# Rotation tables of 64 cosines and 64 sines made ahead of the block loop, and 28 casts moved to steps 24 to 63

## The diff under test

The table of a token shrinks from 384 values to 64 cosines and 64 sines. VectorE makes one angle per frequency instead of two, ScalarE takes its sine, its absolute value and from that the cosine. All 5 chunks (8 own blocks, then 4 x 16 blocks) are made before the first step of stage B; their positions and frequencies are loaded first. The gains are multiplied in by the head normalisation, now six operations on 128 columns instead of one on 768. The rotations subtract in one half and add in the other, with one or two more instructions each. In the loop a table is loaded once per four steps. Casts 0 to 27 begin in steps 24 to 63.

```diff
-TABW = 384
+TABW = 128
-    TC = 4
-    NCH = (NS + NT) // TC
+    TC = 16
+    NCH = 1 + NT // TC
@@ b_sp
-        for t, s_ in ((identf, ident_d), (invf, invf_d), (offs, offs_d), (gmixT, gmixT_d), (gmix, gmix_d)):
-            sp.dma_start(out=t[:], in_=s_[:, :]).then_inc(d_cb, 16)
...
+        sp.dma_start(out=invf[:], in_=invf_d[:, :]).then_inc(d_ca, 16)
+        sp.dma_start(out=pos_i[:, 0:NS], in_=posT_own[:, :]).then_inc(d_ca, 16)
+        sp.dma_start(out=pos_i[:, NS:NS + NT], in_=posT_all[:, :]).then_inc(d_ca, 16)
...
         load(0)
+        for t, s_ in ((identf, ident_d), (gmix, gmix_d), (gmixT, gmixT_d), (gq, gq_d), (gk, gk_d)):
+            sp.dma_start(out=t[:], in_=s_[:, :]).then_inc(d_cb, 16)
         load(1)
+        for c in range(1, NCH):
+            store_tab(c)
@@ b_act
         def sines(c):
-            ac.wait_ge(v_tr, 8 * c + 8)
-            if c >= 2:
-                ac.wait_ge(g_T, 5 * (c - 1))
-            ac.activation(out=cs[c % 2][:], in_=ag[:], func=AF.Sin).then_inc(a_sin, 1)
...
+            ac.activation(out=dst[:, 0:nt, 64:128], in_=ag[:, 0:nt, :], func=AF.Sin).then_inc(a_sin, 1)
+            ac.activation(out=dst[:, 0:nt, 0:64], in_=ag[:, 0:nt, :], func=AF.Abs).then_inc(a_sin, 1)
+            ac.wait_ge(a_sin, 3 * c + 2)
+            ac.activation(out=dst[:, 0:nt, 0:64], in_=dst[:, 0:nt, 0:64], func=AF.Sin, bias=HALF_PI, scale=-1.0).then_inc(a_sin, 1)
...
         ac.preload_act_table_set("trig_and_small")
-        for c in range(NS // TC):
+        for c in range(NCH):
             sines(c)
         ac.preload_act_table_set("natural_log_exp_and_others")
...
-            if n < NB:
-                if chunks_after[n]:
-                    ac.preload_act_table_set("trig_and_small")
-                    for c in chunks_after[n]:
-                        sines(c)
-                    ac.preload_act_table_set("natural_log_exp_and_others")
@@ b_dve
-        for c in range(NS // TC):
+        for c in range(NCH):
             angles(c)
...
-            if n < NB:
-                for c in chunks_after[n]:
-                    angles(c)
@@ heads, in stage B and in the loop (s_kf, gk)
-            dv.tensor_tensor(out=Qsb[b][:], in0=Qsb[b][:], in1=b_hf[:, g, :].unsqueeze(2).to_broadcast([128, 6, 128]), op=ALU.mult).then_inc(v_bf, 1)
+            for h in range(6):
+                m = dv.scalar_tensor_tensor(out=Qsb[b][:, h, :], in0=Qsb[b][:, h, :], scalar=b_hf[:, g, h:h + 1], in1=gq[:], op0=ALU.mult, op1=ALU.mult)
+            m.then_inc(v_bf, 1)
@@ b_pool
-            for c in chunks_after[n]:
-                factors(c)
@@ ac_sp
-                    if 2 <= n + 1 < NT:
-                        load_tab(n + 1)
+                    if n % 4 == 2 and 2 <= n // 4 + 1 < NT // 4:
+                        load_tab(n // 4 + 1)
@@ ac_pool, the rotation of a key block
-            gp.tensor_tensor(out=kr[b][:], in0=K[:], in1=k2[:], op=ALU.add).then_inc(g_kr, 1)
+            gp.tensor_tensor(out=kr[b][:, :, 0:64], in0=K[:, :, 0:64], in1=k2[:, :, 0:64], op=ALU.subtract).then_inc(g_kr, 1)
+            gp.tensor_tensor(out=kr[b][:, :, 64:128], in0=K[:, :, 64:128], in1=k2[:, :, 64:128], op=ALU.add).then_inc(g_kr, 1)
...
-            for i in range(CAST_C * n // NT, CAST_C * min(n + 1, NT) // NT):
+            for i in range(CAST_C * max(n - 24, 0) // (NT - 24), CAST_C * max(min(n + 1, NT) - 24, 0) // (NT - 24)):
                 cast(gp, i)
```

More of the change, by code:

```diff
@@ L34 @@
 BCOLS = 1028
-TABW = 384
+TABW = 128
+HALF_PI = float(np.pi / 2)
 WGU = KC * 1024
@@ L94, in build @@
     ident_d = din("ident", [128, 128])
-    invf_d = din("invfT", [128, 128])
-    offs_d = din("offsT", [128, 128])
+    invf_d = din("invfT", [128, 64])
     tailmask_d = din("tailmask", [128, 1024])
@@ L166, in build @@
     sgn = sb(stAC, "sgn", [128, NS, 4])
+    gk = sb(stAC, "gk", [128, 128])
     NB = NS + 1
-    TC = 4
-    NCH = (NS + NT) // TC
+    TC = 16
+    NCH = 1 + NT // TC
     stB = ExitStack()
@@ L175, in build @@
     gmix = sb(stB, "gmix", [128, D])
[L176 to L179, removed]
+    gq = sb(stB, "gq", [128, 128])
+    invf = sb(stB, "invf", [128, 64])
     pos_i = sb(stB, "pos_i", [128, NS + NT], I32)
     pos = sb(stB, "pos", [128, NS + NT])
[L182 to L187, removed]
+    ag = sb(stB, "ag", [128, TC, 64])
+    kf = sb(stB, "kf", [128, TC, 64])
+    ki32 = sb(stB, "ki32", [128, TC, 64], I32)
+    cs = [sb(stB, "cs%d" % i, [128, TC, TABW]) for i in range(2)]
+    cso = sb(stB, "cso", [128, NS, TABW])
     xt = [sb(stB, "xt%d" % i, [128, D]) for i in range(2)]
@@ L220, in sem_b @@
         return sems_b[-1]
+    d_ca = sem_b("d_ca")
     d_cb = sem_b("d_cb")
@@ L248, in build, with chunk @@
     a_sin = sem_b("a_sin")
[L249 to L253, removed]
+    def chunk(c):
+        return (0, NS) if c == 0 else (NS + (c - 1) * TC, TC)
     def b_sp(sp):
-        for t, s_ in ((identf, ident_d), (invf, invf_d), (offs, offs_d), (gmixT, gmixT_d), (gmix, gmix_d)):
-            sp.dma_start(out=t[:], in_=s_[:, :]).then_inc(d_cb, 16)
[L258 to L261, removed]
+        sp.dma_start(out=invf[:], in_=invf_d[:, :]).then_inc(d_ca, 16)
+        sp.dma_start(out=pos_i[:, 0:NS], in_=posT_own[:, :]).then_inc(d_ca, 16)
+        sp.dma_start(out=pos_i[:, NS:NS + NT], in_=posT_all[:, :]).then_inc(d_ca, 16)
         def load(g):
@@ L279, in store_tab @@
         def store_tab(c):
-            t0 = c * TC - NS
-            sp.wait_ge(g_T, 5 * (c + 1))
-            sp.dma_start(out=tab_scr[t0:t0 + TC].rearrange("t p c -> p t c"), in_=Tch[c % 2][:]).then_inc(d_tb[c % 2], 16)
+            sp.wait_ge(a_sin, 3 * c + 3)
+            sp.dma_start(out=tab_scr[:, (c - 1) * TC * TABW:c * TC * TABW], in_=cs[c % 2][:].rearrange("p t c -> p (t c)")).then_inc(d_tb[c % 2], 16)
         load(0)
+        for t, s_ in ((identf, ident_d), (gmix, gmix_d), (gmixT, gmixT_d), (gq, gq_d), (gk, gk_d)):
+            sp.dma_start(out=t[:], in_=s_[:, :]).then_inc(d_cb, 16)
         load(1)
+        for c in range(1, NCH):
+            store_tab(c)
         for n in range(NB + 1):
@@ L292, in b_sp @@
                 store_q(n - 1)
-            if n >= 1:
-                for c in chunks_after[n - 1]:
-                    store_tab(c)
         for b in range(2):
@@ L298, in b_sp @@
             sp.wait_ge(d_q[b], 32 * len(range(b, NS, 2)))
-            sp.wait_ge(d_tb[b], 16 * len([c for c in range(NS // TC, NCH) if c % 2 == b]))
+            sp.wait_ge(d_tb[b], 16 * len([c for c in range(1, NCH) if c % 2 == b]))
     def b_pool(gp):
@@ L307, in key_weights @@
             gp.dma_start(out=wst[k % 3][:], in_=w_a[:, k, :]).then_inc(d_wst[k % 3], 16)
[L309 to L327, removed]
         def rotate(g):
-            b, at = g % 2, 9 * g
-            T = Town[:, g, :]
+            b, at = g % 2, 11 * g
+            K, Q = Qsb[b], qif[b]
+            C, Sn = cso[:, g, 0:64], cso[:, g, 64:128]
+            C2, S2 = (x.rearrange("p (d a) -> p d a", a=2)[:, :, 0] for x in (C, Sn))
             gp.wait_ge(v_bf, g + 1)
@@ L337, in rotate @@
                 gp.wait_ge(t_qi, g - 1)
[L338 to L341, removed]
+            gp.tensor_tensor(out=q1[:].rearrange("p h (a d) -> p h a d", a=2), in0=K[:].rearrange("p h (a d) -> p h a d", a=2),
+                             in1=C.unsqueeze(1).unsqueeze(1).to_broadcast([128, 6, 2, 64]), op=ALU.mult).then_inc(g_qr, 1)
@@ L342, in rotate @@
+            gp.tensor_tensor(out=q2[:, :, 0:64], in0=K[:, :, 64:128], in1=Sn.unsqueeze(1).to_broadcast([128, 6, 64]), op=ALU.mult).then_inc(g_qr, 1)
+            gp.tensor_tensor(out=q2[:, :, 64:128], in0=K[:, :, 0:64], in1=Sn.unsqueeze(1).to_broadcast([128, 6, 64]), op=ALU.mult).then_inc(g_qr, 1)
             gp.wait_ge(g_qr, at + 3)
-            gp.tensor_tensor(out=qr[b][:], in0=q1[:], in1=q2[:], op=ALU.add).then_inc(g_qr, 1)
-            Q = qif[b]
+            gp.tensor_tensor(out=qr[b][:, :, 0:64], in0=q1[:, :, 0:64], in1=q2[:, :, 0:64], op=ALU.subtract).then_inc(g_qr, 1)
@@ L345, in rotate @@
+            gp.tensor_tensor(out=qr[b][:, :, 64:128], in0=q1[:, :, 64:128], in1=q2[:, :, 64:128], op=ALU.add).then_inc(g_qr, 1)
             gp.wait_ge(a_be, 4 * g + 4)
-            gp.tensor_tensor(out=qi1[:], in0=Q[:], in1=T[:, 256:320].unsqueeze(1).to_broadcast([128, 4, 64]), op=ALU.mult).then_inc(g_qr, 1)
-            gp.tensor_tensor(out=qi2[:, :, 0:32], in0=Q[:, :, 32:64], in1=T[:, 320:352].unsqueeze(1).to_broadcast([128, 4, 32]), op=ALU.mult).then_inc(g_qr, 1)
-            gp.tensor_tensor(out=qi2[:, :, 32:64], in0=Q[:, :, 0:32], in1=T[:, 352:384].unsqueeze(1).to_broadcast([128, 4, 32]), op=ALU.mult).then_inc(g_qr, 1)
@@ L349, in rotate @@
-            gp.wait_ge(g_qr, at + 7)
-            gp.tensor_tensor(out=qi1[:], in0=qi1[:], in1=qi2[:], op=ALU.add).then_inc(g_qr, 1)
+            gp.tensor_tensor(out=qi1[:].rearrange("p h (a d) -> p h a d", a=2), in0=Q[:].rearrange("p h (a d) -> p h a d", a=2),
```

(122 more changed lines are left out.)

11 lines of the change are left out of this document (4 added, 7 removed).

## What the kernel has to compute

```python
h = rms_norm(x, g_mix)
u_pool, q, k, v, qi, ki, wi, xq, gate_logits = split(h @ w_in)
def rotary(x, positions):               # d = 128 for q and k, 64 for qi and ki
    inv_freq = 10000 ** (-arange(0, d, 2) / d)
    cos, sin = cos(pos * inv_freq), sin(pos * inv_freq)
    return concat([x1 * cos - x2 * sin, x2 * cos + x1 * sin])
q  = rotary(rms_norm(q, q_norm_g), positions)      # 6 heads of 128
k  = rotary(rms_norm(k, k_norm_g), positions)
qi, ki = rotary(qi, positions), rotary(ki, positions)
attn = dsa_attention(q, k, v, qi, ki, wi, 256)     # index scores, top 256 keys, softmax
x = x + merged(pool(u_pool), attn, cross(xq, mem), gates) @ w_o
x = x + hierarchical_moe(rms_norm(x, g_ffn))       # 16 experts, two per token
```

## Where the time went without the edit

| | us |
|---|---|
| median of 3 runs | 3868.11 (3865.89 to 3870.6) |
| the profiled execution | 3873.64 |
| its span, slowest core (6) | 3872.1 |
| spans of the eight cores | 3819.2 to 3872.1 |
| TensorE busy (share of the span) | 2729.9 (71%) |
| VectorE busy | 1829.7 (47%) |
| ScalarE busy | 1347.0 (35%) |
| GpSimd busy | 917.8 (24%) |

### One profiled run, no edit

The page is one execution under the profiler, slowest core; times in us unless marked ns, Lnnn a source line. Parts: engine busy times, 40 slices in busy tenths (PEclk is TensorE's granted clock), DMA queues, the critical chain, the costliest instruction groups (busy, mean ns, idle before and its releaser), DMA issues. The chain is left out here.

```text
span 3872.1 us, 50952 instructions; the slowest of 8 cores (3819.2 to 3872.1 us)
## 1 busy us (share of the span) xinstructions
PE 2729.9 (71%) x16289; PEld 1511.6 (39%) x16417; DVE 1829.7 (47%) x2078; ACT 1347.0 (35%) x3239; POOL 917.8 (24%) x1066
## 2 busy tenths in 40 slices
PE   2332777878878787773547247299899794888898
PEld 1221434544445344342336124144444453444454
DVE  2663034677879889699881113122222222323233
ACT  2443445555565554543666122111111111111111
POOL 2664444444333323121000001000010001222232
PEclk9566888989889789796769677599999886989999
DMA  6454888878678668357337985979997624889810
GB/s 154 136 144 131 163 178 188 209 182 214 155 193 205 179 159 217 104 164 158 112 125 235 177 120 80 119 121 130 138 146 128 210 87 172 297 293 313 318 40 1
DMA packets 172913, 638.37 MB, mean 165 GB/s; under 512 B 56208, under 2 KB 85776, under 8 KB 145936
## 3 DMA queue, kind: packets, MB, share of 16 engines
q0 software_dynamic: 51248, 245.49, 37.8%
q1 hardware_dynamic: 112192, 364.06, 29.1%
q10 hardware_dynamic: 9216, 25.56, 1.7%
HBM read 868.49 MB, written 206.44 MB: 278 GB/s over the span
## 5 line engine op out<-in xcount | busy, mean ns | idle before, releaser
L1147 PE MATMUL p_psA<-s_R,s_xT 128*128 128x384 bf16 (+1 forms) x4096 | 807.5, 357 | 139.8 <-DMA s_xT<-xT_all 134.1
L1083 DVE TENSOR_SCALAR_CACHE_REDUCE s_cjunk<-s_sm,s_mid 128x1024 uint8<-128x1024 f32 (+7 forms) x144 | 673.8, 4679 | 18.3 <-DVE s_mid L1081 0.5
L1147 PEld LDWEIGHTS p_psA<-s_R,s_xT 128*128 128x128 bf16 x4096 | 417.8, 104 | 467.8 <-issue 236.2
L1664 PE MATMUL p_psGa<-s_hT,s_R 128*128 128x512 bf16 x1506 | 340.3, 383 | 72.3 <-PEq L1610 58.2
L1218 PE MATMUL p_psO<-s_Vp,s_pT 128*128 128x132 bf16 x1728 | 211.5, 235 | 173.6 <-ACT s_pT L956 172.6
L2289 PE MATMUL p_psG<-s_Wb,s_xgT 128*128 128x512 bf16 x1378 | 310.8, 380 | 4.0 <-DVE s_xgT L2228 2.0
L956 ACT ACTIVATE s_pT<-p_psS 128x384 bf16<-128x384 f32 x576 | 265.3, 486 | 76.0 <-PE p_psS L1209 63.5
L1664 PEld LDWEIGHTS p_psGa<-s_hT,s_R 128*128 128x128 bf16 x1536 | 151.4, 99 | 256.9 <-issue 79.6
L1206 PE MATMUL p_psS<-s_identb,s_mb 128*128 128x384 bf16 x576 | 205.7, 357 | 31.9 <-DMA s_Vp<-V_scr 23.9
L1709 DVE TENSOR_TENSOR s_macc<-s_sg,p_psBr 128x512 f32<-128x512 f32 x32 | 22.0, 687 | 413.5 <-PE p_psBr L1672 413.5
L1182 PE MATMUL p_psS<-s_kiT,s_qiTs 64*128 64x512 bf16 x288 | 110.0, 430 | 145.1 <-ACT s_rh L948 135.0
(11 more groups left out here) (312 smaller groups left out, 4109.7 us busy)
## 6 DMA issues: line engine op xcount, KB each, us to landing
W_scr<-w_exp POOLq DMA_DIRECT2D x64, 1536.0 KB, 19.6
s_xf<-x_all SPq DMA_DIRECT2D x64, 1024.0 KB, 9.2
s_Wb<-W_scr SPq DMA_DIRECT2D x16, 4096.0 KB, 16.3
s_Vp<-V_scr SPq DMA_DIRECT2D x144, 396.0 KB, 7.1
s_KTp<-KT_scr SPq DMA_DIRECT2D x144, 384.0 KB, 5.3
s_xT<-xT_all POOLq DMA_DIRECT2D x64, 512.0 KB, 11.9
s_Wb<-W_scr SPq DMA_DIRECT2D x16, 2048.0 KB, 21.7
s_R<-w_g POOLq DMA_DIRECT2D x16, 1536.0 KB, 19.3
```

The lines of the kernel that those rows point to most:

```text
L1083: dv.tensor_scalar(cjunk[:, 0:L - nA], sm[:, 0:L - nA], mid[:, 0:1], None, op0=ALU.is_ge, op1=ALU.add, accum_out=cnt[:, it:it + 1]).then_i ...
L1147: m = pe.matmul(psA[cg % 2][:, 0:w], lhsT=xT[n % 2][:, kc, :], rhs=WA[:, kc, c0:c0 + w], start=(kc == 0), stop=(kc == KC - 1))
L1664: t = pe.matmul(psGa[br][:, 0:w], lhsT=Wg_[wb][:, kc, br, :], rhs=hT[:, kc, o:o + w], start=(kc == 0), stop=(kc == KC - 1))
```

## Measured

New time over old: 0.9724, so faster.

| | before | after |
|---|---|---|
| median of the timed runs, us | 3869.36 (3865.89 to 3872.36) | 3768.95 (3749.48 to 3931.49) |
| ratio of after to before | | 0.9724, 95% interval 0.9678 to 0.977 |
| the profiled execution, its span, us | 3873.64, 3872.1 | 3777.1, 3775.6 |
| VectorE, GpSimd busy, us | 1829.7, 917.8 | 1784.4, 844.9 |

A forecast was written before the change was run, and what follows sets the result against it. The prediction took stage B as bound by a chain containing the angle work, and early loop steps as waiting on loads beside casts. Its terms, -76 - 95 + 35 + 3 = -133 us, gave 3735 us, range 3675 to 3795.

The forecast's parts named there:

- what the late steps give back: Loop steps 24 to 63: 28 casts where there were 17, expected to give 35 us back.
- the table work taken out of the query stage's steps: Stage B: two chunks of angles, table loads and GpSimd's factors leave eight steps, 10.5 us each, 84 us less.
- all angles standing in front: Before stage B: half as many angles, about 60 us, starting near 6 us; the steps begin 8 us later.
- The early loop steps: Early loop: TensorE's 119.7 us of waits for s_xT, about one per cast, mostly go without casts, 95 us less.
- The prediction's rival: Late steps: each of 28 casts stops TensorE 10 us, waits of 280 us replace 134, about 3938 us; chance of slower 0.03.
- The small operations: Six head operations and two more in the rotation lie beside the path: 0 to 5 us.

## Afterwards

### Why the prediction held, and which of its steps missed

The prediction said 3735 us (3675 to 3795), a gain of 133 us; the kernel took 3768.95 us, about 100 us less than before. The direction and the main mechanisms were right; one term, what the late steps give back, was mis-sized by almost half, 35 us against 63 us. A surplus of 15 us elsewhere, which the prediction had not seen coming, hid half of that in the total.

**The main cause of the gain is the table work taken out of the query stage's steps.** With the new tables alone, and the casts left evenly spread, the kernel took 3799.39 us, ratio 0.9798 to before (0.9743 to 0.9853). The nine steps fell from 33.0 to 22.3 us each on average, as TensorE, ScalarE and VectorE no longer waited behind two chunks of angles. The prediction had 10.5 us less in each of eight steps, 84 us. From the third statistics to the ninth, the time from one step's to the next fell from 32.8 to 22.7 us (median of the cores), close to that. The rest came at the end: from the ninth statistics to the loop it took 84 us before and 47 us after, and TensorE's last wait there, for the loop's first block of x, was 30.7 us before and 16.3 us after. The prediction charged 8 us for all angles standing in front; the steps began 5 us later. Net it said 76 us, and 91 us came. It also took the angles in front for about 60 us of work, half of before. VectorE's angle operations were busy 129 us before and 30 us after; the 66 us until the first statistics hold ScalarE's own work, waits of the two engines for each other and one of 22.1 us for the store of a table as well. No run separates moving this work ahead from making it smaller, so how the gain divides between the two is open.

**The early loop steps.** The prediction said that waits for the projection's block of x, 119.7 us in 12 waits, come from the casts and that 95 us of them would go. Steps 0 to 24 fell by 90 us (391 to 301). The casts are 84 of them, since with the tables alone these steps took 385 us: 10 casts at 8.4 us each. The size was right, but in part by luck. Of the 119.7 us, 30.7 are the one wait before the loop's first matmul and about 17 lie behind step 24; inside these steps it was 72 us. The rest of the 84 us is TensorE's busy time. By the median over the cores its idle time in these steps fell by 64 us and its busy time by 20 us, for the same matmuls at a higher granted clock. These are steps 0 to 24 with the tables alone, and with no cast in them (the changed kernel with its surplus casts moved behind step 44). Behind a stretch and its length stands TensorE's busy time; the clock is the third figure from the end:

```profile
272.20:668.90 396.70, 313.27 (x1787) 173.99 (x1788) 159.94 (x341) 197.60 (x630) 183.33 (x263) 0.88 0.85 178
```

```profile
269.90:569.60 299.70, 289.72 (x1787) 167.35 (x1788) 161.77 (x341) 196.78 (x630) 178.69 (x253) 0.97 0.64 183
```

Putting all 28 casts into these steps cost 283 us, 10.1 us each, with the DMA engines 97% busy.

**What the later steps give back is the step that missed.** The prediction said 35 us; steps 24 to 63 gave back 63 us (954 to 1017). Of these, 49 us are the casts: with the tables alone the same steps took 968 us. The failing step was the reading of the late stretch. It took TensorE's 14.4 us of waits for its x block and a mean DMA share of 0.66 as room in all of it. The waits were read from 900 us on, but step 24 begins at 759 us, and from there on they are 31.4 us. The share was read from 1258 to 1450 us, which lies in steps 44 to 63. These are the kernel before's steps 24 to 44 and 44 to 63; the DMA share is the column before the last:

```profile
758.90:1191.80 432.90, 349.28 (x2234) 199.00 (x2235) 328.00 (x365) 248.45 (x707) 160.43 (x189) 0.88 0.77 180
1191.80:1716.70 524.90, 400.08 (x2789) 238.89 (x2786) 441.15 (x380) 280.57 (x772) 148.73 (x175) 0.86 0.68 176
```

The casts' loss came in the first of them: against the tables alone, steps 24 to 44 took 477 us instead of 431, and steps 44 to 63, where the room had been read, 540 instead of 538.

**By which load the casts cost time is only half known.** Other transfers than TensorE's block of x are late there too: the x load of the row statistics, the keys, the values, the indexer's queries. When ScalarE was spared its wait for x, the largest of the grown waits (31 to 91 us by the median core), these steps took 1015 us instead of 1017, and TensorE waited for its block of x, the values and the indexer's queries instead. So ScalarE's wait is not what costs the time. That no single load is the cause is not shown: in that run SyncE still waited 123.4 us for the same x load before it issued the loads behind it. The crowding alone does delay others: in the changed kernel a load of values issued 2 us ahead of the x load that took 37.7 us took 35.1 us itself. How the 49 us divide between the two ways is open.

**The price goes by rate and by place.** All of these have the new tables:

| casts in steps 24 to 44, and their us | casts in steps 44 to 63, and their us |
|---|---|
| 0: 428 | 0: 538 |
| 9: 431 | 8: 538 |
| 14: 477 | 13: 540 |
| 8 (surplus behind step 44): 437 | 19: 585 |

The even rate is nearly free in both parts. Five casts more cost 46 us in steps 24 to 44, about 9 us each, and 2 us in steps 44 to 63; there the next six cost 45 us, 7 to 8 us each. The prediction's rival, 10 us for each late cast, was therefore wrong as a rule for all 28, but close for those above what a stretch hides. These are single executions, the median over their cores, and a few us are not clear of noise: 8 casts took 6 us more than 9 did.

**The cast move by itself.** On the kernel before it changed nothing measurable (3869.57 and 3875.57 us beside 3867.81 to 3890.01 us): 88 us less early, 82 us more late. On top of the new tables the cores' median span fell from 3770 to 3731 us, and the time from 3799.39 to 3768.95 us, though the two ratios to before, 0.9798 (0.9743 to 0.9853) and 0.9724 (0.9678 to 0.977), overlap at their ends. Why the late loss is 82 us with the old tables and 49 us with the new was not tried; the old ones move three times the bytes in the loop, which would fit.

**The small operations.** The prediction allowed 0 to 5 us for the six head operations and the longer rotations. Steps 24 to 63 are 14 us longer with the new tables at even casts; one head operation in place of six took back 6 us, which is not clear of noise. The other 8 us, and the 9 us after the loop, are not explained.

### What to carry to other kernels

Work placed inside a step costs the step if its result stands in another engine's in-order list, so taking it out can pay even though nothing in front hides it: here the tables, made smaller and put in front, began the steps 5 us later and brought 96 us. A background DMA stream has a rate that a stage hides and a price above it. Find the rate for each stretch of the stage, from rows that cover that stretch, and fill each up to it: the same five extra casts cost 46 us in one stretch and 2 us in the next. And a wait that grew is not yet the cause: take it away, and see whether the time goes or only the name of the wait; then check that the late transfer does not hold up something else, such as the list that issued it.

### What the runs showed of the hardware

With two casts of 1.5 MB begun 15 us apart, a 1 MB load of another queue took 37.7 us to land, where the loop's median is 7.6 us; the median hid it. In steps that had saturated the DMA engines (share 0.97), a cast cost 10.1 us. Where the share with the casts in it was 0.64 to 0.76 (median of the cores) they cost next to nothing, and at 0.84 to 0.85 the last five or six cost 7 to 9 us each, well short of full engines. The same matmuls of steps 0 to 24 kept TensorE busy 291 us at a mean granted clock of 0.97 of full speed, 311 us at 0.89 and 340 us at 0.77 (medians with 0, 10 and 28 casts in these steps), so the casts cost busy time there as well as idle time. Six operations of 128 columns took 345 ns each, 2.1 us, where one of 768 took 0.96 us, and yet of the 27 us that VectorE did less, no more than 6 us came back as time, which is not clear of noise.
